# The first two query strips as one pair with a Strassen unit, in a two-layer fp32 encoder trunk

## The edit

Strips t = 0 and t = 1 of Q are taken as a fourth pair (`j == PAIRS`) by the code that takes the pairs of K and V, with sums of their own for the unit (`q_sum`, `q_mix_hi`, `q_mix_lo`); the second strip's values go to `kq` in `q_second`, which VectorE runs. In the pair's second half TensorE transposes strip 0 after two plain pieces (n = 3), makes its first half of scores after four (n = 5) and its second half at the end of the pair (n = 7); before, that last one stood two pieces ahead of the end of strip 1. On VectorE and ScalarE the work behind the pair is written out in a new order. From strip t = 2 on the code is as it was.

```diff
--- before.py
+++ after.py
@@ -219,6 +224,8 @@
         o_n = place(9728, TB, SW)
         kv_rows = place(1024, 4, SEQ)
         kv_sum = place(2048, 4, 2, P)
+        q_rows = place(BACK, 4, SEQ)
+        q_sum = place(9728, 4, 2, P)
 
 
         squares = place(BACK, TB, D)
...
-            longer = min(max((s - S_KV) // 2 - 1, 0), PAIRS - 1)
+            longer = min(max((s - S_KV) // 2 - 1, 0), PAIRS)
             return s * HALVES + LATER + KV_LONGER * longer
+
+        def kv_summed_at(j):
+            return 5 + 2 * (j - 1) + (5 if j == PAIRS else 0)
+
+        def second_strip(j, tb):
+            return o_n[:, tb] if j == PAIRS else v[:, tb, j * SW:(j + 1) * SW]
 
...
 
             def load_kv_pair(j):
 
-                at, col_k, col_v = strip_at(S_KV + 2 * j), j * SW, j * SW + D
+                at = strip_at(S_KV + 2 * j)
+                view, col_k, col_v = (q_view[0], 0, SW) if j == PAIRS else (kv_view, j * SW, j * SW + D)
                 pieces = [(2 * n, col_k) for n in range(2, HALVES)]
                 pieces += [(0, col_k), (2, col_k), (2, col_v), (0, col_v)]
...
@@ -529,9 +543,9 @@
             load_mlp(0)
             load_strip(S_KV, in_rows(kv_view, 0), after_mlp=True)
             load_strip(S_KV + 1, in_rows(kv_view, D))
-            for j in range(1, PAIRS):
+            for j in range(1, PAIRS + 1):
                 load_kv_pair(j)
-            for t in range(PAIRS):
+            for t in range(2, PAIRS):
                 load_strip(S_Q + t, in_rows(q_view[0], t * SW))
...
@@ -935,15 +949,13 @@
                 kv_hi(j, range(14, 15))
                 kv_copy(j, 10, X[0], kq[:, 1], 1)
                 kv_hi(j, range(15, 19))
-                if j + 1 < PAIRS:
-                    kv_hi(j + 1, range(1))
-                    kv_last_copies(j)
-                    kv_hi(j + 1, range(1, 6))
-                else:
-                    split(S_Q, 0)
-                    kv_last_copies(j)
-                    for g in range(1, NG):
-                        split(S_Q, g)
+                kv_hi(j + 1, range(1))
+                kv_last_copies(j)
+                kv_hi(j + 1, range(1, 3))
+                if j + 1 == PAIRS:
+                    act.wait_ge(kv_summed, kv_summed_at(PAIRS))
+                    nc.scalar.activation(q_mix_hi[:], q_sum, ACT.Copy).then_inc(kv_mixed, 1)
+                kv_hi(j + 1, range(3, 6))
 
 
             def exps(t, hcs):
...
@@ -955,24 +967,34 @@
                                              bias=row_bias[:, t, 2 * hc + qb:2 * hc + qb + 1], scale=SM_SCALE,
                                              accum_out=row_sum[:, t, 2 * hc + qb:2 * hc + qb + 1]).then_inc(exp_done, 1)
 
-            for t in range(2 * PAIRS):
+            kv_hi(PAIRS, range(6, 8))
+            act.wait_ge(pe_done, strip_at(S_Q))
+            act.dma_start(lam_in[:].rearrange("p a b -> p (a b)"),
+                          lam.rearrange("l a b -> (l a b)").partition_broadcast(P)).then_inc(lam_landed, 16)
+            kv_hi(PAIRS, range(8, 13))
+            kv_first_copies(PAIRS)
+            kv_hi(PAIRS, range(13, 15))
+            kv_copy(PAIRS, 10, X[0], kq[:, 1], 1)
+            kv_hi(PAIRS, range(15, 19))
+            kv_last_copies(PAIRS)
+            split(S_Q + 2, 0)
+            split(S_Q + 2, 1)
+            split(S_Q + 2, 2)
+            exps(0, (0, 1))
+            act.wait_ge(lam_dot, 2)
+            nc.scalar.activation(lam_exp[:], lam_dots[:], ACT.Exp).then_inc(lam_exped, 1)
+            split(S_Q + 2, 3)
+            exps(0, (2, 3))
+            for t in range(2, 2 * PAIRS):
                 s = S_Q + t
                 for g in range(NG):
                     if g == 3 and t < PAIRS:
-                        kq_copy(t % 2, s, 2 * (R_ATT[("q", t - 1)] + 1) if t else 2 * (R_K + PAIRS))
+                        kq_copy(t % 2, s, 2 * (R_ATT[("q", t - 1)] + 1))
                     if t < 2 * PAIRS - 1:
                         split(s + 1, g)
                     else:
                         plain_lot(1, g)
                         h_squares(3, g, H_O + NG * t - NG * PAIRS + g + 1)
-                    if t == 0 and g == 0:
-
-                        act.wait_ge(pe_done, strip_at(S_Q))
-                        act.dma_start(lam_in[:].rearrange("p a b -> p (a b)"),
-                                      lam.rearrange("l a b -> (l a b)").partition_broadcast(P)).then_inc(lam_landed, 16)
-                    if t == 0 and g == 2:
-                        act.wait_ge(lam_dot, 2)
-                        nc.scalar.activation(lam_exp[:], lam_dots[:], ACT.Exp).then_inc(lam_exped, 1)
                     if g == 3 and 0 <= t - 2 < PAIRS:
 
...
+            def q_second():
+
+                dve.wait_ge(t_ready, 2 * (R_ATT[("q", 0)] + 1))
+                dve.wait_ge(pe_done, strip_at(S_Q + 2))
+                dve.wait_ge(kv_summed, kv_summed_at(PAIRS) + 2)
+                for tb in range(TB):
+                    nc.vector.scalar_tensor_tensor(kq[:, tb], PAIR[1][tb][:], rms[:, 2, tb:tb + 1], o_n[:, tb],
+                                                   ALU.mult, ALU.subtract).then_inc(kq_out, 1)
+
+            dve.wait_ge(t_taken, 2 * R_H[1] + 2)
+            kv_sums(kv_rows, kv_sum, a_hi0, a_lo0, 0)
             kv_lo(1, range(3))
-            kv_low()
+            kv_low(kv_mix_lo, kv_sum, kv_mix_hi, 1)
             kv_lo(1, range(3, 4))
             k_turned(0)
             kv_lo(1, range(4, 6))
@@ -1443,31 +1474,29 @@
                 kv_lo(j, range(16, 19))
                 k_second(j)
                 rope(j)
-                if j + 1 < PAIRS:
-                    kv_lo(j + 1, range(2))
-                    v_second(j)
+                kv_lo(j + 1, range(2))
+                v_second(j)
+                if j + 1 == PAIRS:
+                    kv_sums(q_rows, q_sum, b_hi0, b_lo0, kv_summed_at(PAIRS) - 5)
+                    kv_lo(PAIRS, range(2, 3))
+                    kv_low(q_mix_lo, q_sum, q_mix_hi, 3)
+                    kv_lo(PAIRS, range(3, 5))
+                else:
                     kv_lo(j + 1, range(2, 5))
-                    k_turned(j)
-                    kv_lo(j + 1, range(5, 6))
-                    v_rest(j)
-                else:
-                    split(S_Q, 0)
-                    v_second(j)
-                    split(S_Q, 1)
-                    split(S_Q, 2, (0,))
-                    k_turned(j)
-                    split(S_Q, 2, (1,))
-                    v_rest(j)
-                    split(S_Q, 3)
...
                                                        o_rms[:, u, 2 * hh + tb:2 * hh + tb + 1], None, ALU.mult)
                     last.then_inc(o_done, 1)
 
-            for t in range(2 * PAIRS):
+            def q_turned(u):
+                for b in range(2):
+                    dve.wait_ge(t_ready, 2 * R_ATT[("q", u)] + b + 1)
+                    nc.vector.tensor_copy(q_t[:, 2 * b:2 * b + 2, :], T[b][:].rearrange("p (c t) -> p c t", c=2)).then_inc(t_taken, 1)
+
+            kv_lo(PAIRS, range(6, 15))
+            k_first(PAIRS)
+            kv_lo(PAIRS, range(15, 16))
+            k_second(PAIRS)
+            rope(PAIRS)
+            kv_lo(PAIRS, range(16, 19))
+            v_second(PAIRS)
+            split(S_Q + 2, 0)
+            q_turned(0)
+            split(S_Q + 2, 1)
+            split(S_Q + 2, 2, (0,))
+            maxima(0, 0)
+            lambda_dots()
+            split(S_Q + 2, 2, (1,))
+            split(S_Q + 2, 3, (0,))
+            maxima(0, 1)
+            q_second()
+            rope(PAIRS + 1)
+            negative_lambda()
+            differences(0)
+            split(S_Q + 2, 3, (1,))
+            for t in range(2, 2 * PAIRS):
                 s = S_Q + t
                 for g in range(NG):
...
@@ -2016,6 +2070,8 @@
                 kv_mixed_piece(j, 6, X[0], a11, True, True)
                 kv_mixed_piece(j, 7, PAIR[0][0], a12, False, True)
                 pe.wait_ge(v_done, j)
+                if j == PAIRS:
+                    pe.wait_ge(kv_mixed, 4)
                 kv_mixed_piece(j, 8, PAIR[1][0], s4, True, False)
                 pe.wait_ge(kv_copied, 4 * (j - 1) + 1)
                 kv_mixed_piece(j, 9, X[0], s2, False, False, True)
@@ -2025,7 +2081,15 @@
                 kv_mixed_piece(j, 12, X[0], s1, False, False, True)
                 for n in range(2, HALVES):
                     kv_plain(j, n + 11, n, PAIR[1], (False, n == 2), n == HALVES - 1)
-                    if n == 5:
+                    if j == PAIRS and n == 3:
+                        attention(1, 0)
+                    elif j == PAIRS and n == 5:
+                        pe.wait_ge(kv_copied, 4 * j)
+                        pe.wait_ge(kv_summed, kv_summed_at(j) + 2)
+                        attention(1, 1)
+                    elif j == PAIRS and n == 7:
+                        attention(1, 2)
+                    elif j < PAIRS and n == 5:
                         pe.wait_ge(rope_done, j + 1)
```

(87 more changed lines are left out.)

## The computation

```python
D_MODEL, SEQ, N_HEADS, HEAD_DIM = 2048, 256, 8, 128      # all float32
def shared_kv(x, g, w_kv, cos, sin):
    h = rms_norm(x, g)
    kv = h @ w_kv                                        # [256, 2048] x [2048, 4096]
    k = kv[..., :D_MODEL].reshape(b, s, N_HEADS, 2, HEAD_DIM)
    v = kv[..., D_MODEL:].reshape(b, s, N_HEADS, 2 * HEAD_DIM)
    return apply_partial_rope(k, cos, sin), v

def diff_attention(h, k, v, w_q, lam, subln_g, w_o, cos, sin, layer_idx):
    q = (h @ w_q).reshape(b, s, N_HEADS, 2, HEAD_DIM)    # [256, 2048] x [2048, 2048]
    q = apply_partial_rope(q, cos, sin)
    lam_full = exp(sum(lam[0] * lam[1])) - exp(sum(lam[2] * lam[3])) + lam_init
    # per block of 128 queries
    sc = einsum("bqhcd,bkhcd->bhcqk", qb, k) * sm_scale  # masked by chunks of 64
    p = softmax(sc)
    a = p[:, :, 0] - lam_full * p[:, :, 1]
    o = einsum("bhqk,bkhe->bqhe", a, v)
    return (rms_norm(o, subln_g) * (1.0 - lam_init)) @ w_o
```

## Where the time went without the edit

| | before |
|---|---|
| time, median of 3 runs | 1786.91 us (1786.77 to 1787.15) |
| time of the profiled execution | 1786.59 us |
| span of the profiled execution | 1784.8 us |
| PE (TensorE matmul) busy | 1775.7 us (99%), 8100 instructions |
| DVE (VectorE) busy | 1512.6 us (85%) |
| ACT (ScalarE) busy | 1215.3 us (68%) |
| chain of work that ended last | PE 98%, all else about 0% |
| DMA | 348.83 MB, 195 GB/s over the span |
| granted TensorE clock | 0.999 of full speed |

### Its profile

The page is one execution under the profiler, slowest core; times in us unless marked ns, Lnnn a source line. Parts: engine busy times, 40 slices in busy tenths (PEclk is TensorE's granted clock), DMA queues, the critical chain, the costliest instruction groups (busy, mean ns, idle before and its releaser), DMA issues.

```text
span 1784.8 us, 21406 instructions
## 1 busy us (share of the span) xinstructions
PE 1775.7 (99%) x8100; PEld 1473.4 (83%) x8100; DVE 1512.6 (85%) x1540; ACT 1215.3 (68%) x1513; POOL 12.1 (1%) x17
## 2 busy tenths in 40 slices
PE   9999999999999999999999999999999999999998
PEld 7888888888888888888888888888888888888886
DVE  7888999999898987877757776889998999998986
ACT  7677777777777775755445555677777777767772
POOL 0000000000000000000000000000000000000000
PEclk9999999999999999999999999999999999999999
DMA  8555657565656565555564446465656565655572
GB/s 312 179 181 179 237 176 242 176 207 189 214 189 229 193 202 198 161 194 198 185 212 159 132 158 212 165 213 172 206 189 220 177 237 187 217 189 189 198 248 96
DMA packets 178663, 348.83 MB, mean 195 GB/s; under 512 B 10624, under 2 KB 10752, under 8 KB 178176
## 3 DMA queue, kind: packets, MB, share of 16 engines
q1 hardware_dynamic: 177984, 346.02, 57.5%
q10 hardware_dynamic: 576, 1.44, 0.2%
HBM read 345.32 MB, written 2.10 MB: 195 GB/s over the span
## 4 chain that ended last, share of the span: by engine, by line
PE 98%; issue 0%; DMA 0%; DVE 0%; POOL 0%; SPq 0%; DVEq 0%; POOLq 0%; ACT 0%; ACTq 0%
PE bank L1673 15%; PE bank L1675 15%; PE bank L1674 15%; PE bank L1679 13%; PE bank L1681 13%; PE bank L1680 13%; PE bank L1638 4%; PE bank L1640 4%; PE bank L1639 4%; PE bank L1708 2%; PE bank L1665 1%; DMA h<-in_x 0%; PE bank L2041 0%; PE bank L1914 0%; PE bank L2040 0%
## 5 line engine op out<-in xcount | busy, mean ns | idle before, releaser
L1037 DVE TENSOR_TENSOR w_lo<-raw,w_hi 128x1024 fp32r<-128x1024 f32 x392 | 469.5, 1220 | 4.2 <-ACT w_hi L591 3.3
L597 ACT ACTIVATE w_hi<-raw 128x1024 fp32r<-128x1024 f32 x224 | 236.9, 1058 | 224.7 <-DVE raw L1053 147.5
L1679 PE MATMUL bank<-w_hi,u_hi_a 128*128 128x512 f32 x896 | 349.1, 390 | 0.0
L1681 PE MATMUL bank<-w_hi,u_lo_a 128*128 128x512 f32 x896 | 348.7, 389 | 0.0
L1680 PE MATMUL bank<-w_lo,u_hi_a 128*128 128x512 f32 x896 | 348.6, 389 | 0.0
L1673 PE MATMUL bank<-w_hi,mix_hi 128*128 128x512 f32 x828 | 323.9, 391 | 0.0
L1675 PE MATMUL bank<-w_hi,mix_lo 128*128 128x512 f32 x828 | 322.3, 389 | 0.0
L1674 PE MATMUL bank<-w_lo,mix_hi 128*128 128x512 f32 x828 | 322.2, 389 | 0.0
L1031 DVE TENSOR_TENSOR w_lo<-arena,w_hi 128x2048 fp32r<-128x2048 f32 x110 | 248.3, 2287 | 49.0 <-ACT w_hi L585 49.0
L585 ACT ACTIVATE w_hi<-arena 128x2048 fp32r<-128x2048 f32 x110 | 207.7, 1908 | 20.9 <-PE bank L1675 17.9
L591 ACT ACTIVATE w_hi<-raw 128x1024 fp32r<-128x1024 f32 x168 | 174.2, 1053 | 41.7 <-DMA raw<-in_w_mlp_in 37.3
(11 more groups left out here) (228 smaller groups left out, 2643.4 us busy)
## 6 DMA issues: line engine op xcount, KB each, us to landing
raw<-in_w_mlp_in SPq DMA_DIRECT2D x240, 512.0 KB, 5.2
arena<-in_w_mlp_out SPq DMA_DIRECT2D x240, 512.0 KB, 6.5
raw<-in_w_kv SPq DMA_DIRECT2D x64, 512.0 KB, 4.5
raw<-in_w_q SPq DMA_DIRECT2D x32, 512.0 KB, 5.4
raw<-in_w_o SPq DMA_DIRECT2D x32, 512.0 KB, 4.6
arena<-in_w_mlp_in SPq DMA_DIRECT2D x16, 512.0 KB, 6.3
raw<-in_w_mlp_out SPq DMA_DIRECT2D x16, 512.0 KB, 4.8
raw<-in_pool_w SPq DMA_DIRECT2D x4, 512.0 KB, 9.9
```

The costliest lines, as they stand in the source:

```text
L597: nc.scalar.activation(w_hi[:, slot], raw_half[half][:, i], ACT.Copy).then_inc(hi_ready, 1)
L1037: nc.vector.tensor_tensor(w_lo[:, slot], raw_half[half][:, i], w_hi[:, slot].bitcast(F32), ALU.subtract).then_inc(lo_ready, 1)
L1679: nc.tensor.matmul(bank[:], hi, w_hi[:, slot, kk, :], start=False, stop=False, skip_group_check=True)
L1681: return nc.tensor.matmul(bank[:], lo, w_hi[:, slot, kk, :], start=False, stop=False, skip_group_check=True)
```

## Forecast, written ahead of the run

TensorE, never idle where the change acts, was taken to bound the kernel, so only its executed work or new waits count: -1.4 + about 5.6, given as +4.3 us, makes 1791.2 us, range 1787.0 to 1794.5.

## On the chip

The edit hardly moved the run time (+0.20%).

| | before | after |
|---|---|---|
| time, median | 1786.90 us (1786.48 to 1787.22, 17 runs) | 1790.37 us (1789.13 to 1791.35, 17 runs) |
| ratio | | 1.0020, 95% interval 1.0013 to 1.0027 |
| profiled execution, its span | 1786.59 us, 1784.8 us | 1790.03 us, 1788.2 us |
| PE busy, instructions | 1775.7 us, 8100 | 1774.8 us, 8094 |
| DVE busy | 1512.6 us | 1527.6 us |

A forecast was written before the change was run, and what follows sets the result against it.

The forecast's parts named there:

- about 5.6: At the pair's end: the predicted TensorE waits taken together, about 5.6 us, set against the 1.4 us saved.
- The saving: In the query unit: seven mixed pieces of six products replace four plain of twelve, 42 for 48, taking 1.4 us off.
- The sums: ScalarE and VectorE get sums and three more pieces to split, carried by the K/V pairs before without holding TensorE.
- The wait for the differences: At the pair's end: TensorE waits for the differences, 0 to 2 us from late scores, 3 to 5 us from late VectorE.
- 0 to 2 us for the late scores: Pair's end: second-half scores come after it, with second-strip scaling and rope (2.8 us) before the differences; wait 0 to 2 us.
- 3 to 5 us for a VectorE that comes late: Pair's end: delayed loads and piece 6's low part ahead of the second half's maxima make VectorE late, 3 to 5 us.
- The late second half: Second-half scores are made only after the pair's end; TensorE needs the differences two pieces later, 5.4 us.
- The first half's maxima: In the pair's second half: a short TensorE wait for these maxima was called likely, without a size.
- a delay that the prediction did name: VectorE takes the first strip's end and rope (2.8 us) ahead of the last three low parts, delaying loads behind them.
- The strongest other side: Pair's end: loads land early enough for VectorE to start the maxima at once; wait nearly vanishes, about 1786.0 us; no chance given.

## Review

### Why the prediction was right, and where it was not

The kernel before takes 1786.9 us and the changed one 1790.4 us, 0.19% more. The prediction was 1791.2 us (+4.3) in a range of 1787.0 to 1794.5 us, with a chance of 0.56 for slower by over 0.2% and 0.42 for within 0.2%. The direction and the size are right; which of the two classes came true the measurement leaves open (0.13% to 0.27%). The terms of its sum, -1.4 and about 5.6, make +4.2, not +4.3, which changes nothing.

**Main cause.** TensorE is busy 99% of the time and was never held up before between the first pair of K/V strips and the second MLP, so new waits of its own are paid in full. The change takes six products of 0.227 us off (1.4 us) and brings 4.9 us of waits, from two causes on VectorE. The larger is the unit's sums: 3.9 us of VectorE's work ahead of low parts in the last K/V pair. Each low part frees one of the four load buffers, so the loads behind it start later, ScalarE meets the pieces later, and TensorE waits 1.5 us in the unit and 1.2 us ahead of the first scores. With the sums left out the kernel took 1787.6 us and those waits were gone; with the five sums made twice (2.7 us more) it took 1793.4 us and TensorE came to the first scores 2.7 us later. The smaller is the order at the pair's end, where VectorE takes the low part of piece 6 ahead of the second half's maxima, and the second strip's scaling and rope ahead of the differences: 2.2 us around the differences. With that low part behind the differences the kernel took 1789.1 us and 0.3 us of that wait was left; with this and the sums left out it took 1786.8 us. The scaling and the rope were not moved in a run, so their own share is not shown.

**The saving.** The prediction counted 42 products for 48, 1.4 us. The trace after has 8094 products for 8100, at the same pace.

**The sums.** It said that ScalarE and VectorE get sums and three more pieces, "which the K/V pairs before it carry without holding TensorE". That step failed. The K/V pairs share one set of sums that was made before the first of them; the query pair needs its own, made inside a K/V pair, where VectorE's low parts set when loads start. This cost 2.8 us by the run without the sums, and the waits in the unit were not foreseen at all.

**The wait for the differences.** Two terms met there: 0 to 2 us for the late scores with the scaling and rope beside them, and 3 to 5 us for a VectorE that comes late to the second half's maxima. Together they measured 2.2 us (0.3 for the rope, 1.9 for the differences). The mechanism was there, late maxima behind the low part of piece 6 and the scaling and rope inside the stretch. The size was too large. The maxima started at 945.48, 2.9 us after the first of their scores (942.58), where they can start 0.9 us after it, as they did when the low part of piece 6 was put behind the differences; they came 2.0 us late, not 3 to 5 us. This does not come from the sums: with these left out, the maxima still began 2.7 us after their scores (942.73 and 939.99). And of the 2.8 us of scaling and rope most fell into time in which VectorE had waited 1.93 us for ScalarE's exponentials before: from the maxima to the end of the differences took 6.9 us for 6.1 us.

**The late second half.** In the kernel before, with the scores made as late but the scaling left to ScalarE, they took no time (1786.8 us); the differences were ready 0.6 us ahead of TensorE. What makes the difference in the changed kernel is a VectorE that comes late to them: with the low part of piece 6 behind the differences it was there in time, and though it still made the scaling, 0.3 us of the wait was left.

**The first half's maxima.** A short wait for them was called likely. There was none: they ended at 941.2 us and the scores behind them started at 942.58, on time. Instead the first scores themselves waited 1.2 us for the copy of the transposed strip. On the way to it stands a delay that the prediction did name, for another wait: the load that this copy's chain waits for was issued only behind the first strip's rope and the low part after it.

```profile
927.67 4.24 DMA raw<-in_w_q
```

So the waits came to 4.9 us for a predicted 5.6 us for partly other reasons: one cause, the sums, was missed, and another was sized too high by about as much. That the sum came out near was to that extent luck.

**The strongest other side.** About 1786.0 us was named for loads that land early enough. Without the sums and with the low part of piece 6 behind the differences the kernel came to 1786.8 us; the saving of 1.4 us went into shorter waits of the next two strips.

### What to carry to other kernels

When one engine's work saved is paid with another's, follow what the other engine releases and not only whether it has idle time: VectorE was busy 85% and had gaps, yet 3.9 us of work put ahead of its low parts started a load 2.8 us later, and TensorE paid when its lead was used up. A wait that is taken away ahead of such a chain comes back at its end (copying one strip sooner took a wait of 1.2 us away and the kernel took 1791.0 us); the chain itself has to be shortened. Where a step is shared by several users, look at whether the next user can share it too before counting it as free.

### What the runs showed of the hardware

A wait of TensorE can cost clock as well. In the profiled execution of the changed kernel with the unit's five sums made twice, after the wait of 3.2 us that ended at 919.16, the granted clock (the column after POOL) fell from 1.00 to 0.50 of full speed, which is the 1.2 GHz level, and was back at 1.00 from 924 us on:

```profile
919.00:920.00 1.00, 0.84 (x4) 0.70 (x5) 0.98 (x1) 0.93 (x2) 0.00 (x0) 1.00 0.08 18
920.00:921.00 1.00, 1.00 (x5) 0.78 (x4) 0.73 (x1) 0.24 (x1) 0.00 (x0) 0.69 0.73 223
921.00:922.00 1.00, 1.00 (x4) 0.80 (x3) 0.49 (x1) 0.00 (x0) 0.00 (x0) 0.50 0.86 217
```

Products then started every 0.43 us in place of 0.23 us, eight of them, which is about 1.6 us. Not all of it came on top of the waits: in this execution the second wait of the unit (1.2 us in the changed kernel) is gone, and the one ahead of the first scores is 0.5 us in place of 1.2 us. The profiled execution with the transposed strip copied sooner had such a stretch too (0.50 from 953 to 958 us, after waits of 1.4 and 1.9 us), and its time of 1793.5 us was the highest of its runs. In the profiled execution of the changed kernel the clock stayed at 1.00 through its waits, of 1.9 us at the most. The Trainium skill (TensorE: Matmul & The Clock Gate, Part 1) gives two states for the clock gate that follows TensorE's activity, 1.2 GHz and 2.4 GHz. The 0.50 and 1.00 of these rows agree with that, and the 0.69 fits a microsecond that holds some time of each: the products were about 0.23 us apart up to the one at 920.46 and 0.43 us apart behind it.
